# Gate branch first, then pooling branch, in the first stage of a streaming encoder kernel on eight cores

## The chip, the cores and the metric

The kernel runs on the 8 cores of one Trainium2 chip. Every core runs the same program on its own data, and nothing is exchanged between cores. The metric is the device time in microseconds of the slowest core. Each core has TensorE (matmuls, results in 8 PSUM banks), VectorE, ScalarE, GpSimd and SyncE, each with its own queue of instructions worked off in order, and 16 DMA engines that all queues share. Below, `PE`, `DVE`, `ACT`, `POOL` and `SP` are these five engines in the profile's rows; `PEld` is TensorE's weight load.

## What is computed

One encoder layer with two parallel token mixers on the same normalised input, cut to its core:

```python
h = rmsnorm(x, norm_g)
a, g_a, u, v, g_b, r_a, r_b = split(h @ w_in)          # 512,512,512,512,512,1024,1024 columns
# branch A: trailing-window mean minus the token, windows 2/4/8/16 on four channel groups
pa  = pool_mix(a, previous 15 rows)                    # cumulative-sum form
pa  = einsum('blgc,gcd->blgd', pa, w_pool) * pool_scale
y_a = (silu(g_a) * pa) @ w_a
# branch B: layer-normalised v, mixed over 128 positions per group, gated by u
v_hat = layernorm(v, ln_g, ln_b)
y_b = (silu(g_b) * u * (w_s v_hat + b_s)) @ w_b
y = rmsnorm(x + (sigmoid(r_a) * y_a + sigmoid(r_b) * y_b) @ w_o, final_g)
```

There are 4 prompt streams of 8192 rows and 32 sample streams of 64 rows, 1024 channels. The pooling state and `v_hat` of the sample rows are outputs too.

## The kernel before

Each core has 4096 prompt rows, in 8 tiles of 512 rows, and 256 sample rows, one tile `"s"`. The first stage works on prompt tile 0 and the sample tile together, because the weights are still arriving from memory then; prompt tiles 1 to 7 follow one by one, each with the same steps.

The parts of a tile are groups `g` of 128 channels. `h` is held transposed (`hT`), and a group is 8 matmuls over the 1024 input channels into one PSUM bank: 512 columns wide for a prompt tile, 256 for the sample tile (`win_group`, L410).

- The gate branch (`"B"`) of group g is `gate_groups` on TensorE: the gate `gb`, then `u`. ScalarE makes the SiLU of `gb` (`b_gate`, L679), VectorE multiplies `u` into it (`u_gate`, L896). `z_group` (L460) mixes the normalised `v` over positions, and VectorE's `spatial` (L906, L911) adds the bias and multiplies, into `s_bf`. SiLU results have two buffers, so `b_gate` of g=2 and 3 waits for `spatial` of g-2.
- The pooling branch (`"A"`) of group g is `pool_groups`: for the prompt tile first `carry_in` (L435, the 16 rows before the tile), then `a` and its gate `ga`. ScalarE copies `a` out of PSUM (`a_copy`, L665 and L661) and makes the SiLU of `ga` (`a_gate`, L672). For the prompt tile VectorE makes the g+1 window sums (`window_sums`, L856), the mean (L874), the repair of the first 16 rows (L862, L865), the carry for the next tile (L867) and the gated result (`pool_gate`, L891). For the sample tile GpSimd makes the sums (`sample_sums`, L1092 and L1101), and VectorE only the mean and the gate, where `PAIR_MEAN` says so. `a` of the sample tile has one buffer, `tmp[9]`: its `a_copy` waits for the mean of the sample group before, which stands in ScalarE's queue ahead of all that follows. The group order of the branch is 0, 1, 3, 2.
- `w_pool` is multiplied into the `a` columns of `w_in` on the chip: `fold(h)` (L421) is 16 matmuls into four banks for groups 2h and 2h+1, and the four banks are cast back into `Win`, banks 1 and 3 by ScalarE (L711) and 0 and 2 by VectorE (L885). The first group that reads the folded weights waits for these copies (`fold_ready`, called in `carry_in` and in `win_group`).

The first stage is a list written out by hand, `PAIR`: (branch, `"p"` or `"s"`, g), worked through in the same order by TensorE, ScalarE and VectorE. `PAIR_Z` says after which entry which `z_group` and `spatial` stand, `PAIR_MEAN` where VectorE takes the sample tile's mean and gate, and `PAIR_FOLD` ahead of which entry `fold(h)` and its copies stand. Ahead of the list stand the transposes, `v` of both tiles and the gate branch's `gb` and `u` of prompt groups 0 and 1. At entry 0 two small products follow: `b2` (L561, for the bias) and `tails` (L566, the sample streams' earlier rows), the latter copied out by ScalarE (L767). Behind the list come `merge_groups` (L410, L473, L481): for output block j first `ra` and `rb`, then `ya`, which at j=0 waits for all four `fad` signals of the tile (the pooling branch's results), then `yb`.

Banks are taken in rotation, the next of 8 for each group; TensorE waits when the bank's last reader isn't through.

The order of the weight loads is the list `ORDER` on GpSimd's queue. `load_weights(n)` issues its next n entries between GpSimd's other work; `Wp` stands for two loads (`cp` and `Wp`), `("WaT", h)` is what `fold(h)` reads. SyncE's queue holds the loads of `xh`, the tables and the bias, and then, behind a wait for `fold(1)`, `ln_g` and `ln_b`; then, behind a wait for the last weight, the next tile's rows.

Of the kernel before, what the change touches and what calls it, by code (L numbers as in the profile page):

```python
# [21 lines left out]
C_A, C_GA, C_U, C_V, C_GB, C_RA, C_RB = 0, 512, 1024, 1536, 2048, 2560, 3584  # L22
# [23 lines left out]
class Counting:  # L46


    def _same(self, *args, **kwargs):
# [7 lines left out]

PAIR = (("B", "s", 0), ("B", "s", 1), ("A", "p", 0), ("A", "s", 0), ("A", "p", 1), ("B", "p", 2), ("A", "s", 1),  # L60
        ("B", "s", 2), ("A", "p", 3), ("B", "p", 3), ("A", "s", 3), ("B", "s", 3), ("A", "p", 2), ("A", "s", 2))


PAIR_Z = {0: ("p", 0), 1: ("s", 0), 2: ("p", 1), 3: ("s", 1), 6: ("p", 2), 8: ("s", 2), 10: ("p", 3), 12: ("s", 3)}
PAIR_MEAN = {4: 0, 7: 1, 11: 3, 13: 2}
PAIR_FOLD = {0: 0, 6: 1}


def build_program(NT):
# [44 lines left out]
    with ExitStack() as st:  # L114
        def sb(name, shape, dt):
            return st.enter_context(nc.sbuf_tensor(name, list(shape), dt))
# [9 lines left out]
        Wp = sb("Wp", [P, 4, P], BF16)  # L126
# [30 lines left out]
        xs1 = Wof[:, 0:1024]  # L157
# [3 lines left out]
        WaT = Wof[:, 2048:4096].bitcast(BF16).rearrange("p (h g d) -> p h g d", h=2, g=2)  # L161
# [29 lines left out]
        def sum_of(t, i):  # L191
            return mgf[:, 1024 + 320 * (i % 2):1344 + 320 * (i % 2)] if t == "s" else tmp[2 + i % 2]
# [135 lines left out]
        def tensor_program(pe):  # L328
# [3 lines left out]
            def bank(key, emptied_by=None):  # L332

                i = n_groups[0] % 8
                n_groups[0] += 1
                if held[i] is not None:
                    by, k = held[i]
                    pe.wait_ge(*by.at(k))
                held[i] = emptied_by
                bank_of[key] = i  # L340
                return ps[i]
# [3 lines left out]
            def landed(*names):  # L345

                for name in names:
                    if name not in seen:
                        seen.add(name)
                        pe.wait_ge(*land[name].at(name))  # L350
# [63 lines left out]
            def fold(h):  # L414

                landed("Wp", ("WaT", h))
                for i in range(4):
                    b = bank(("fold", h, i), (folded if i % 2 else foldv, (h, i)))
                    for k in range(4):
                        kc, g = 2 * i + k // 2, k % 2  # L420
                        last = pe.matmul(out=b[:, k * P:(k + 1) * P], lhsT=WaT[:, h, g, kc * P:(kc + 1) * P],  # L421
                                         rhs=Wp[:, 2 * h + g, :], start=True, stop=True)
                    last.then_inc(*mm.next(("fold", h, i)))
# [15 lines left out]
            def pool_groups(t, g):  # L439
                if t == 0:  # L440
                    carry_in(g)
                win_group(("a", t, g), t, C_A + g * P, (acp, (t, g)))
                win_group(("ga", t, g), t, C_GA + g * P, (silu, ("ga", t, g)))

            def gate_groups(t, g, early=False):
                if not early:
                    win_group(("gb", t, g), t, C_GB + g * P, (silu, ("gb", t, g)))
                win_group(("u", t, g), t, C_U + g * P, (ugd, (t, g)))

            def z_group(t, g):  # L450
                b = bank(("z", t, g), (zbd, (t, g)))
                if g == 0:
                    if t in (0, "s"):
                        pe.wait_ge(*aset.at("WTs" if t == "s" else "WTp"))
                    if t == 0:
                        pe.wait_ge(*nrd.at((0, 0)))
                    pe.wait_ge(*nrm.at((t, subs_of(t) - 1)))
                n, W = n_of(t), WTs if t == "s" else WTp
                for s in range(subs_of(t)):
                    last = pe.matmul(out=b[:, s * P:(s + 1) * P], lhsT=n[:, s, g * P:(g + 1) * P], rhs=W[:, g, :],  # L460
                                     start=True, stop=True)
                last.then_inc(*mm.next(("z", t, g)))
# [83 lines left out]

            for i, (branch, which, g) in enumerate(PAIR):
                t = "s" if which == "s" else 0
                if i in PAIR_FOLD:
                    fold(PAIR_FOLD[i])  # L550
                if branch == "A":
                    if t == 0 and g == 0:
                        pe.wait_ge(*htc.at("h"))
                    pool_groups(t, g)
                else:
                    gate_groups(t, g)
                if i in PAIR_Z:
                    if i == 0:
                        b = bank("b2", (made, ("b2", 3)))
                        pe.wait_ge(*made.at("WT32"))  # L560
                        pe.matmul(out=b[:, :], lhsT=ones[:, :], rhs=WT32, start=True, stop=True).then_inc(  # L561
                            *mm.next("b2"))
                        b = bank("tails", (aset, "tails"))
                        landed("cp", "Wp")
                        for g4 in range(4):
                            last = pe.matmul(out=b[:, g4 * 64:(g4 + 1) * 64], lhsT=Wp[:, g4, :], rhs=cpb[:, g4, :],  # L566
                                             start=True, stop=True)
                        last.then_inc(*mm.next("tails"))
                    z_group("s" if PAIR_Z[i][0] == "s" else 0, PAIR_Z[i][1])
            for j in range(8):  # L570
# [33 lines left out]
        def scalar_program(act):  # L604
# [104 lines left out]
            def fold_copy(h, i):  # L709
                act.wait_ge(*mm.at(("fold", h, i)))  # L710
                act.activation(out=Win[:, h, 2 * i:2 * i + 2, :].rearrange("p k n -> p (k n)"),  # L711
                               in_=ps[bank_of["fold", h, i]][:, :], func=AF.Copy).then_inc(*folded.next((h, i)))
# [34 lines left out]

            for i, (branch, which, g) in enumerate(PAIR):
                t = "s" if which == "s" else 0
                if i in PAIR_FOLD:  # L750
                    fold_copy(PAIR_FOLD[i], 1)
                    fold_copy(PAIR_FOLD[i], 3)
                if branch == "A":

                    was = {0: None, 1: None, 3: 1, 2: 0}[g]
                    if t == 0:
                        carry_copy(g)
                        a_copy(t, g, *(() if was is None else ((car, (t, was)),)))
                    else:
                        last = {0: None, 1: 0, 3: 1, 2: 3}[g]  # L760
                        a_copy(t, g, *(() if last is None else ((mean, (t, last)),)))
                    a_gate(t, g, *(() if was is None else ((fad, (t, was)),)))
                else:
                    b_gate(t, g, *(((sd, (t, g - 2)),) if g >= 2 else ()))
                if i == 0:
                    act.wait_ge(*mm.at("tails"))
                    act.activation(out=tails[:, :, :], in_=ps[bank_of["tails"]][:, 0:256].rearrange(  # L767
                        "p (g l) -> p g l", g=4), func=AF.Copy).then_inc(*aset.next("tails"))
# [38 lines left out]
        def vector_program(dve):  # L807
# [169 lines left out]

            for i, (branch, which, g) in enumerate(PAIR):
                t = "s" if which == "s" else 0
                if i in PAIR_FOLD:  # L980
                    fold_copy(PAIR_FOLD[i], 0)
# [7 lines left out]
                if i == 0:  # L989
# [16 lines left out]
                    dve.wait_ge(*made.at(("invc", 3)))  # L1006
                if i in PAIR_Z:
                    spatial("s" if PAIR_Z[i][0] == "s" else 0, PAIR_Z[i][1])
                if i in PAIR_MEAN:
                    window_mean("s", PAIR_MEAN[i], sum_of("s", PAIR_MEAN[i]))  # L1010
                    pool_gate("s", PAIR_MEAN[i])
            for j in range(8):
# [31 lines left out]
        def gpsimd_program(pool):  # L1044
# [40 lines left out]
            def sample_sums(g, before):  # L1085
# [10 lines left out]
                for i in range(g + 1):  # L1096
                    k, dst = 1 << i, sum_of("s", i)
                    lo = H - w + 2 * k
                    if i > 0:
# [3 lines left out]
                    src = dst  # L1103


            ORDER = [C_V, ("x", 0, 2), ("x", 0, 3), C_V + 256, ("x", "s", 0), C_GB, "xs1", C_U, "Wp", ("WaT", 0), C_GA,
                     C_GB + 256, C_U + 256, ("WaT", 1), C_GA + 256]
            for i in range(4):
                ORDER += [C_RA + i * 256, C_RB + i * 256, ("Wa", i), ("Wb", i)]

            def load_weights(n):
                for _ in range(n):
                    w = ORDER.pop(0)
                    if w == "Wp":
# [37 lines left out]
            v_root("s", 1)  # L1152
            load_weights(len(ORDER))
            for s in range(2):
# [4 lines left out]
            before = None  # L1159
            for i, (branch, which, g) in enumerate(PAIR):  # L1160
                if branch == "A" and which == "s":
# [241 lines left out]
```

## Time and profile before

| | |
|---|---|
| time, median of 3 runs | 807.86 us (807.69 to 808.02) |
| the profiled execution's own time | 807.6 us |
| its span (core 5, the slowest; all cores 804.8 to 805.8) | 805.8 us |
| busy share of the span: PE, DVE, ACT, POOL | 98%, 61%, 34%, 16% |
| granted TensorE clock, 24 to 141 us, a share of full speed | 1.00 |
| mean busy share of the DMA engines in the first four of 40 slices of the span | 8, 9, 9 and 9 tenths |

A row of the timeline gives the start in us from the span's start, the length in us, the engine, the line of the kernel, the operation, what it writes and reads, and how many instructions are merged in it; in brackets the engine's idle time before it and what ended that. The end of a matmul is modelled and overlaps the next one's start by about 0.16 us, so the time that TensorE spends on a piece is read from start to start. VectorE's and ScalarE's instructions overlap their followers by up to 0.1 us in the same way. A DMA row gives the size and the time from its issue to its landing.

### The profile page before, as it was taken

How to read it: one execution, taken by the hardware profiler on the slowest of the kernel's cores; microseconds unless marked ns; L12 is line 12 of the kernel's file. 1: busy time of each engine (PE TensorE's matmuls, PEld its weight loads, DVE VectorE, ACT ScalarE, POOL GpSimd, SP SyncE). 2: the span in 40 equal slices, each digit the busy share in tenths (PEclk: the TensorE clock that was granted, in tenths of full speed). 3: DMA queues.
4: the chain of work that ended last, by engine and by line, in shares of the span. 5: the costliest groups of instructions: out<-in, count | busy, mean ns of one | idle time of the engine just before them, and what ended most of it. 6: DMA issues, size and time to landing. Idle time of an engine off the chain costs nothing.

```text
span 805.8 us, 12783 instructions; the slowest of 8 cores (804.8 to 805.8 us)
## 1 busy us (share of the span) xinstructions
PE 791.9 (98%) x4036; PEld 384.1 (48%) x4036; DVE 494.1 (61%) x798; ACT 277.1 (34%) x465; POOL 126.1 (16%) x301
## 2 busy tenths in 40 slices
PE   7999999999999999999999999999999999999996
PEld 3666448444444444444444444444444444444442
DVE  4677537668545855477545855477545855477445
ACT  4643224242423333242423333242423333242222
POOL 5643303120103000110103000110103000120001
PEclk9999999999999999999999999999999999999999
DMA  8999783660151503241151503342251503354002
GB/s 197 187 167 168 160 185 65 231 180 1 28 131 53 157 1 62 96 148 61 27 131 53 156 2 62 95 148 63 27 131 53 157 1 59 99 124 137 1 1 112
DMA packets 50121, 78.98 MB, mean 98 GB/s; under 512 B 31916, under 2 KB 32172, under 8 KB 49800
## 3 DMA queue, kind: packets, MB, share of 16 engines
q1 hardware_dynamic: 44870, 61.19, 26.9%
q0 software_dynamic: 5184, 16.98, 12.5%
q8 instruction: 34, 0.56, 0.3%
q14 instruction: 31, 0.25, 0.1%
q10 hardware_dynamic: 2, 0.00, 0.0%
HBM read 67.19 MB, written 18.50 MB: 106 GB/s over the span
## 4 chain that ended last, share of the span: by engine, by line
PE 95%; POOL 1%; DMA 1%; ACT 1%; issue 1%; DVE 1%; POOLq 0%; SPq 0%; DVEq 0%; ACTq 0%
PE ps L410 58%; PE ps L487 15%; PE ps L473 7%; PE ps L481 7%; PE ps L584 6%; PE ps L460 1%; DMA xr<-xp 1%; PE ps L398 1%; ACT junk L624 0%; POOL stats L1079 0%; DVE xn L826 0%; POOL stats L1063 0%; POOL stats L1082 0%; ACT hT L636 0%; PE ps L381 0%
## 5 line engine op out<-in xcount | busy, mean ns | idle before, releaser
L410 PE MATMUL ps<-hT,Win 128*128 128x512 bf16 (+1 forms) x2304 | 487.5, 367 | 0.0
L410 PEld LDWEIGHTS ps<-hT,Win 128*128 128x128 bf16 x2304 | 223.8, 98 | 237.6
L919 DVE TENSOR_TENSOR tmp<-ps,tmp 128x512 f32<-128x512 f32 (+1 forms) x144 | 95.1, 661 | 150.0 <-PE ps L473 125.4
L487 PE MATMUL ps<-Wo,mg 128*128 128x512 bf16 x512 | 111.8, 379 | 0.0
L691 ACT ACTIVATE tmp<-ps 128x512 f32<-128x512 f32 (+1 forms) x72 | 41.3, 574 | 144.4 <-PE ps L410 144.3
L1060 POOL TENSOR_SCALAR stats<-stats 128x1 f32<-128x1 f32 (+1 forms) x69 | 14.4, 209 | 456.3 <-ACT junk L624 287.1
L487 PEld LDWEIGHTS ps<-Wo,mg 128*128 128x128 bf16 x512 | 50.1, 98 | 60.2
L930 DVE TENSOR_TENSOR xr<-ps,xr 128x512 f32<-128x512 f32 x68 | 46.6, 689 | 46.2 <-PE ps L487 46.2
L473 PE MATMUL ps<-fa,Wa 128*128 128x512 bf16 x256 | 65.7, 379 | 0.0
L481 PE MATMUL ps<-s_bf,Wb 128*128 128x512 bf16 x256 | 65.7, 379 | 0.0
L856 DVE TENSOR_TENSOR tmp<-tmp 128x512 f32<-128x512 f32 (+4 forms) x80 | 55.7, 697 | 15.7 <-DVE tmp L848 5.5
L700 ACT ACTIVATE tmp<-ps 128x512 f32<-128x512 f32 (+1 forms) x72 | 41.2, 573 | 63.9 <-PE ps L410 63.8
L706 ACT ACTIVATE junk<-xr 128x1024 bf16<-128x1024 f32 x34 | 35.9, 1057 | 75.0 <-DVE xr L930 75.0
L936 DVE SCALAR_TENSOR_TENSOR xr<-xr,stats,fg_row 128x1024 f32<-128x1024 f32 x34 | 43.4, 1278 | 10.8 <-POOL stats L1063 10.8
L922 DVE TENSOR_TENSOR mg<-tmp 128x512 bf16<-128x512 f32 x64 | 45.3, 709 | 7.0 <-DVE tmp L919 0.5
L584 PE MATMUL ps<-Win,hT 128*128 128x512 bf16 x224 | 49.5, 379 | 0.0
L643 ACT ACTIVATE n_buf<-ps,stats 128x512 bf16<-128x512 f32 x31 | 24.1, 777 | 62.0 <-POOL stats L1082 62.0
L679 ACT ACTIVATE tmp<-ps 128x512 f32<-128x512 f32 x32 | 19.1, 596 | 76.0 <-DVE s_bf L911 45.7
L1063 POOL TENSOR_TENSOR stats<-stats,cols 128x1 f32<-128x1 f32 (+1 forms) x69 | 40.8, 591 | 10.5 <-POOL stats L1060 0.4
L481 PEld LDWEIGHTS ps<-s_bf,Wb 128*128 128x128 bf16 x256 | 25.0, 98 | 30.2
L473 PEld LDWEIGHTS ps<-fa,Wa 128*128 128x128 bf16 x256 | 25.0, 98 | 30.3 <-issue 0.3
L830 DVE SCALAR_TENSOR_TENSOR xn<-xr,stats,g_row 128x1024 bf16<-128x1024 f32 x29 | 37.1, 1279 | 0.6 <-PE ps L398 0.6
(114 smaller groups left out, 513.6 us busy)
## 6 DMA issues: line engine op xcount, KB each, us to landing
xr<-xp SPq DMA_DIRECT2D x62, 512.0 KB, 8.5
yp<-xr SPq DMA_DIRECT2D x32, 512.0 KB, 2.7
Win<-w_in POOLq DMA_DIRECT2D x16, 512.0 KB, 26.5
Wo<-w_o POOLq DMA_DIRECT2D x2, 1024.0 KB, 12.6
xr<-xp POOLq DMA_DIRECT2D x2, 512.0 KB, 11.3
Wo<-w_at POOLq DMA_DIRECT2D x2, 512.0 KB, 22.7
Wa<-w_a POOLq DMA_DIRECT2D x4, 256.0 KB, 35.8
Wb<-w_b POOLq DMA_DIRECT2D x4, 256.0 KB, 36.5
```

What stands on the lines that cost most here:

```text
L410: last = pe.matmul(out=b[:, 0:width(t)], lhsT=win_w(kc, c0), rhs=hT[t][:, kc, :], start=(kc == 0), stop=(kc == 7))
L473: last = pe.matmul(out=b[:, 0:width(t)], lhsT=quarter(Wa, kc, j), rhs=fa_of(t)[:, kc, :], start=(kc == 0), stop=(kc == 3))
L481: last = pe.matmul(out=b[:, 0:width(t)], lhsT=quarter(Wb, kc, j), rhs=s_of(t)[:, kc, :], start=(kc == 0), stop=(kc == 3))
L487: last = pe.matmul(out=b[:, :], lhsT=mg_of(t)[:, kc, s * P:(s + 1) * P], rhs=Wo[:, h, kc, :], start=(kc == 0), stop=(kc == 7))
L584: last = pe.matmul(out=b[:, :], lhsT=hT[t][:, kc, s * P:(s + 1) * P], rhs=Win[:, BLK_V:BLK_V + 2, kc, :], start=(kc == 0), stop=(kc == 7))
L691: act.activation(out=sa_of(t, j), in_=ps[bank_of["ra", t, j]][:, 0:width(t)], func=AF.Sigmoid).then_inc(*sig.next(("ra", t, j)))
L700: act.activation(out=sb_of(t, j), in_=ps[bank_of["rb", t, j]][:, 0:width(t)], func=AF.Sigmoid).then_inc(*sig.next(("rb", t, j)))
L856: dve.tensor_tensor(out=dst[:, lo:L], in0=src[:, lo:L], in1=src[:, lo - k:L - k], op=ALU.add).then_inc(*sums.next((t, g, i)))
L919: dve.tensor_tensor(out=slot, in0=ps[bank_of[key, t, j]][:, 0:n], in1=slot, op=ALU.mult).then_inc(*myd.next((key, t, j)))
L922: dve.tensor_tensor(out=mg_of(t)[:, j, :], in0=sa_of(t, j), in1=sb_of(t, j), op=ALU.add).then_inc(*mgd.next((t, j)))
L930: dve.tensor_tensor(out=x[:, h * 512:(h + 1) * 512], in0=ps[bank_of["o", t, s, h]][:, :], in1=x[:, h * 512:(h + 1) * 512], op=ALU.add).the ...
L936: dve.scalar_tensor_tensor(out=x[:, :], in0=x[:, :], scalar=o_stat((t, s), 2), in1=fg_row[:, :], op0=ALU.mult, op1=ALU.mult).then_inc(*yd. ...
```

## The change

The first stage's list is put in another order: the gate branch of prompt and sample tile for all groups comes first (entries 0 to 5), and the pooling branch behind it (entries 6 to 13). `z_group` follows entry by entry up to entry 7. The sample tile's means move to entries 8, 10, 12 and 13. `fold(0)` stands ahead of entry 6 and `fold(1)` ahead of entry 10; each is directly followed by a prompt pooling group that reads the weights it makes. The product `tails` and its copy move from entry 0 to entry 6; `b2` stays at entry 0. In `ORDER`, `C_GB + 256` and `C_U + 256` move ahead of `Wp`, `("WaT", 0)` and `C_GA`.

```diff
-PAIR = (("B", "s", 0), ("B", "s", 1), ("A", "p", 0), ("A", "s", 0), ("A", "p", 1), ("B", "p", 2), ("A", "s", 1),
-        ("B", "s", 2), ("A", "p", 3), ("B", "p", 3), ("A", "s", 3), ("B", "s", 3), ("A", "p", 2), ("A", "s", 2))
+PAIR = (("B", "s", 0), ("B", "s", 1), ("B", "p", 2), ("B", "s", 2), ("B", "p", 3), ("B", "s", 3), ("A", "p", 0),
+        ("A", "s", 0), ("A", "p", 1), ("A", "s", 1), ("A", "p", 3), ("A", "s", 3), ("A", "p", 2), ("A", "s", 2))
...
-PAIR_Z = {0: ("p", 0), 1: ("s", 0), 2: ("p", 1), 3: ("s", 1), 6: ("p", 2), 8: ("s", 2), 10: ("p", 3), 12: ("s", 3)}
-PAIR_MEAN = {4: 0, 7: 1, 11: 3, 13: 2}
-PAIR_FOLD = {0: 0, 6: 1}
+PAIR_Z = {0: ("p", 0), 1: ("s", 0), 2: ("p", 1), 3: ("s", 1), 4: ("p", 2), 5: ("s", 2), 6: ("p", 3), 7: ("s", 3)}
+PAIR_MEAN = {8: 0, 10: 1, 12: 3, 13: 2}
+PAIR_FOLD = {6: 0, 10: 1}
...
+                    if i == 6:
                         b = bank("tails", (aset, "tails"))
...
-                if i == 0:
+                if i == 6:
                     act.wait_ge(*mm.at("tails"))
...
-            ORDER = [C_V, ("x", 0, 2), ("x", 0, 3), C_V + 256, ("x", "s", 0), C_GB, "xs1", C_U, "Wp", ("WaT", 0), C_GA,
-                     C_GB + 256, C_U + 256, ("WaT", 1), C_GA + 256]
+            ORDER = [C_V, ("x", 0, 2), ("x", 0, 3), C_V + 256, ("x", "s", 0), C_GB, "xs1", C_U, C_GB + 256, C_U + 256,
+                     "Wp", ("WaT", 0), C_GA, ("WaT", 1), C_GA + 256]
```

## Rows read from the trace of the kernel before

**Rows 1.** The page: shares of the chain that ended last

```profile
PE 95%; POOL 1%; DMA 1%; ACT 1%; issue 1%; DVE 1%; POOLq 0%; SPq 0%; DVEq 0%; ACTq 0%
```

**Rows 2.** Timeline, TensorE, 0 to 40 us: start, length, work

```profile
13.49 1.33 PE L398 MATMUL ps<-Win,hT 128*128 128x256 bf16 x8
...
30.32 1.91 PE L398 MATMUL ps<-Win,hT 128*128 128x256 bf16 x16 [1.77 <-ACT hT L636]
...
38.09 0.62 PE L421 MATMUL ps<-Wp,Wo 128*128 128x128 bf16 x8
...
38.95 0.61 PE L421 MATMUL ps<-Wp,Wo 128*128 128x128 bf16 x8 [0.24 <-ACT Wo L646]
```

**Rows 3.** Timeline, TensorE, 40 to 83 us: the first stage's pieces

```profile
42.26 1.10 PE L561 MATMUL ps<-mg,ones 128*128 128x512 f32 x2 [0.95 <-ACT Wo L646]
...
43.30 0.39 PE L460 MATMUL ps<-WTp,n_buf 128*128 128x128 bf16 x4
43.53 1.91 PE L410 MATMUL ps<-hT,Win 128*128 128x256 bf16 x16
45.27 0.28 PE L460 MATMUL ps<-WTs,junk 128*128 128x128 bf16 x2
...
45.59 3.61 PE L410 MATMUL ps<-hT,Win 128*128 128x512 bf16 x16
...
58.23 1.06 PE L421 MATMUL ps<-Wp,Wo 128*128 128x128 bf16 x16
...
82.75 1.03 PE L473 MATMUL ps<-fa,Wa 128*128 128x512 bf16 x4
```

**Rows 4.** DMA issues between 8.5 and 9.2 us: KB, us to landing

```profile
Win<-w_in POOLq DMA_DIRECT2D x1, 512.0 KB, 19.3
```

**Rows 5.** DMA issues at 19.6 us: KB, us to landing

```profile
Win<-w_in POOLq DMA_DIRECT2D x1, 512.0 KB, 27.4
```

**Rows 6.** Timeline, GpSimd, 18 to 110 us: three loads issued

```profile
18.02 1.68 POOL L1046 DMA_DIRECT2D Win<-w_in  x3
```

**Rows 7.** Timeline, ScalarE, 18 to 110 us: copies out of PSUM

```profile
41.90 1.08 ACT L711 ACTIVATE Win<-ps 128x512 bf16<-128x512 f32 x2
...
47.58 0.60 ACT L665 ACTIVATE tmp<-ps 128x512 f32<-128x512 f32 x1 [1.56 <-PE ps L410]
```

**Rows 8.** Timeline, VectorE, 18 to 110 us: the first stage's pieces

```profile
43.43 0.42 DVE L896 TENSOR_TENSOR Wo<-ps,Wo 128x256 f32<-128x256 f32 x1 [3.25 <-PE ps L561]
...
47.45 0.42 DVE L896 TENSOR_TENSOR Wo<-ps,Wo 128x256 f32<-128x256 f32 x1
...
48.77 0.17 DVE L848 COPY tmp<-carry 128x16 f32<-128x16 f32 x1
...
55.48 1.49 DVE L856 TENSOR_TENSOR tmp<-tmp 128x514 f32<-128x514 f32 x2 [0.17 <-DVE tmp L848]
...
59.18 0.42 DVE L874 SCALAR_TENSOR_TENSOR mg<-mg,tmp 128x256 f32<-128x256 f32 x1
...
60.17 0.68 DVE L896 TENSOR_TENSOR tmp<-ps,tmp 128x512 f32<-128x512 f32 x1
60.77 1.28 DVE L885 CAST Win<-ps 128x512 bf16<-128x512 f32 x2
61.97 0.74 DVE L906 SCALAR_TENSOR_TENSOR tmp<-ps,cols,B 128x512 f32<-128x512 f32 x1
...
63.49 0.42 DVE L896 TENSOR_TENSOR Wo<-ps,Wo 128x256 f32<-128x256 f32 x1
...
77.16 2.29 DVE L856 TENSOR_TENSOR tmp<-tmp 128x518 f32<-128x518 f32 x3 [0.17 <-DVE tmp L848]
79.56 0.95 DVE L874 SCALAR_TENSOR_TENSOR tmp<-tmp 128x512 f32<-128x512 f32 x1
```

**Rows 9.** Timeline, GpSimd, 79.2 to 80.7 us: sums of the sample tile

```profile
79.27 0.69 POOL L1101 TENSOR_TENSOR mg<-tmp 128x280 f32<-128x280 f32 x1 [2.00 <-ACT tmp L661]
...
80.10 0.90 POOL L1101 TENSOR_TENSOR mg<-mg 128x272 f32<-128x272 f32 x1
```

## The prediction, made before the changed kernel was run

> **What bounds the kernel now.** I read the chain of waits first: TensorE is 95% of it [rows 1], so a microsecond of its idle time is a microsecond of the result, and the change is worth what it does to TensorE's gaps; its work stays the same, instruction for instruction. Then TensorE's timeline of the first stage. The list starts with `fold(0)` at 38.09 [rows 2] and ends with the first `ya` at 82.75 [rows 3], 44.66 us. Between them the reader sees two gaps, 0.24 at 38.95 and 0.95 at 42.26 [rows 2, 3], both behind a bank that ScalarE still reads for the sample tile's `v`. From start to start the pieces are: 8 matmuls 512 wide 1.73 ((3.61 - 0.16)/2, the 0.16 being the modelled overlap), a pair of 256-wide groups 1.74 (43.53 to 45.27), z of the prompt 0.23 (43.30 to 43.53), z of the sample with the carry product 0.32 (45.27 to 45.59, which I split 0.12 and 0.20), `b2` with `tails` 1.04 (42.26 to 43.30, split 0.92 and 0.12), a fold 0.90 (1.06 - 0.16) [rows 3]. All of it: 2 folds 1.80, 8 sample entries 13.92, 2 prompt gate entries 6.92, 4 prompt pooling entries 14.64, z 1.40, `b2` and `tails` 1.04, the first `ra` and `rb` 3.46: 43.18. So the true idle time in the stage is 44.66 - 43.18 = 1.48 us, and that is all that can be won. VectorE and ScalarE do not hold TensorE up anywhere else in it.
>
> **Weights: hidden.** The loads from `C_U` to the old `C_U + 256` only change places among themselves. `C_U`, issued at 8.64, landed 19.3 later, at 27.9 [rows 4]; the last of them, issued at about 19.1, landed 27.4 later, at 46.5 [rows 5]. The same bytes in another order are all there by 46.5 again. First needs in the new order: `C_GB + 256` at 42.8 and `C_U + 256` at 44.6, now first and second of these loads, a quarter and half of the way from 27.9 to 46.5; `Wp` and `WaT` 0 at 53.9, `C_GA` at 58.7. None waits. GpSimd issues four loads instead of three in the turn at 18.02, one third of 1.68 more [rows 6], and one fewer in the turn before; its next work, the statistics of `v`, came at 21.1 and hides it. SyncE's wait for `fold(1)` ends about 10 us later, which moves `ln_g` and `ln_b`; their reader stands behind the first merge, more than 20 us on. The next tile's rows hang on the last weight, whose bytes and place stay. If this cover failed, one megabyte more to wait for is about 4 us (18.6 us over some four and a half loads).
>
> **Entries 0 to 5: the two gaps go.** With `fold(0)` away, the four banks it took shift the rotation: `gb` of entry 0 starts at 38.09, and `b2` gets a bank that ScalarE has left before it starts. TensorE: entry 0 is 1.74 + 0.92 + 0.23, to 40.98; entry 1, 1.86, to 42.84; entry 2, 3.46 + 0.23, to 46.53; entry 3 to 48.39, entry 4 to 52.08, entry 5 to 53.94. Each bank's last reader is through by then.
> VectorE: ScalarE's first SiLU can take the place of the fold copies at 41.90 [rows 7], so VectorE starts at about 42.4 instead of 43.43. Its pieces [rows 8]: `u_gate`, B2, the reciprocal counts and z of prompt group 0 take 4.02 (43.43 to 47.45), a sample entry 1.32 (47.45 to 48.77), a prompt `u_gate` 0.60 and `spatial` 1.52 (60.17 to 60.77, 61.97 to 63.49). So: 46.42, 47.74, 49.86, 51.18; entry 4 waits for `u` of group 3 (51.85): 51.95 + 2.12 = 54.07; entry 5: 55.39.
>
> **Entry 6: first new stall.** In the order of before other groups stood between each fold and its first reader; now `carry_in` waits directly behind `fold(0)`. TensorE has issued it by 53.94 + 0.90 = 54.84. VectorE casts its two banks behind entry 5: 55.39 + 1.20 (60.77 to 61.97 [rows 8]) and the tail, 56.7. TensorE goes on at 56.8: 1.95 us idle. ScalarE's two casts, 1.08 [rows 7], end earlier.
>
> **Entry 10: second.** TensorE: `a` of group 0 done at 58.73, entry 6 at 60.81, entry 7 at 62.67, `a` of group 1 at 64.60, entry 8 at 66.33, entry 9 at 68.07, `fold(1)` issued at 68.97. `a` reaches VectorE 0.96 after TensorE's end (copy at 47.58, 0.26 behind the end of its group, plus 0.60 and 0.1 [rows 7]). The window sums and gate of group 1 take 3.70 (55.48 to 59.18); a sum is 0.80 (77.16 to 79.56 is three), so group 0 is 2.90, group 2 without contention 4.50, group 3 5.30; a sample mean and gate 0.99 (59.18 to 60.17) [rows 8]. VectorE: 59.69 + 2.90 = 62.59, z of prompt 3 64.11, z of sample 3 65.10, group 1 from 65.56 to 69.26, sample mean 0 to 70.25, casts of `fold(1)` to 71.53. ScalarE is no earlier: its `a_copy` of sample 1 waits for that mean (69.7), and its casts stand behind. TensorE goes on at 71.65: 2.7 us idle.
>
> **The first `ya`: third.** `a` of group 3 done at 73.58; VectorE 74.54 + 5.30 = 79.84; the sample mean 1 at 80.3 and its gate at 80.9. Now a chain through ScalarE: `a_copy` of sample 3 waits for that mean and `a_gate` for that gate, and `a_copy` of prompt group 2, whose matmuls ended at 78.98, stands behind both: done at about 82.0. Group 2's sums start at 82.1 and at 4.50 end at 86.6. But GpSimd makes the four sums of sample group 3 in this time. The rows show what two such instructions do to each other: VectorE's mean at 79.56 took 0.95 instead of about 0.75 beside GpSimd's sum of 79.27, and GpSimd's next, at 80.10, 0.90 instead of about 0.65 [rows 8, 9]: they take turns. About three sums of GpSimd each hold VectorE for some 0.55: +1.6, to 88.2. TensorE has `ra` and `rb` done at 85.91 and waits with `ya` until 88.3: 2.4 idle. The bounds of this term are 0 and four whole sums, 2.6.
> The Trainium skill (SBUF — State Buffer, "SBUF: two separate sides") says that VectorE with two SBUF inputs and GpSimd share one port pair as an exclusive lock, held for a whole instruction. By that rule the sum would come near the upper bound, some +2.6; by a plain sharing in proportion, as the merged durations of the same stretch would suggest, about +1.2. The 0.95 and 0.90 side by side agree with turns.
>
> **Behind it.** The sample mean of group 3 now stands at entry 12 and that of group 2 at 13, with GpSimd's three sums between: VectorE begins the merges about 5 us behind `ya`. The bank of that `ya` is asked for again only after eight groups, 10.4 us, so TensorE does not wait; ScalarE's table load, now late too, lies in the same cover. From there TensorE runs without gaps as before, so the shift stays whole to the end: nothing there waits for something fixed in time.
>
> **Sum.** Stalls 1.95 + 2.7 + 2.4 = 7.05, less 1.48 removed: +5.6; by times, `ya` at 88.3 instead of 82.75, +5.5. The profiled execution took 807.6 (span 805.8); 807.6 + 5.5 = 813.1. The median of the runs is 0.26 above it: 813.4.
>
> **Rivals.** (1) TensorE's clock falls in a stall. At 13.49 eight matmuls took 1.33 where sixteen of the same take 1.91 at 30.32: the low level's tail. The longest gap that the high one survives in the rows is the 1.77 at 30.32 [rows 2]; the new ones are 1.95, 2.7 and 2.4, all longer. A fall costs the time of what is then computed once more: at least one group, 1.73, perhaps two. Time 815 to 817. Against it: the gaps are hardly longer than the one survived. The Trainium skill (TensorE: Matmul & The Clock Gate, "Part 1: The HAM clock gate") lets idleness take the clock back to 1.2 GHz; the trace shows only the climb. (2) VectorE is not behind: B2 or the entries go faster than my pieces, each fold wait is only the copies behind the last matmul (a cast can't begin before its bank's matmuls end, and one takes some 0.6 to 0.7; so about 0.9 past the fold's issue), 0.9 twice, and `ya` waits about 1.5: +3.3 - 1.5, some 809.5. Against it: the pieces are rows of this very work. (3) The other side: the fold copies end before TensorE asks and `fad` is there in time, so that only the removed 1.48 is left: 806.4. It decides at 54.84 and 68.97: the casts would have to be through by then, VectorE about 2 and 2.6 us earlier than summed. For it: VectorE has spare time in the stage. Against it: a cast cannot begin before its fold. (4) A weight is late after all, at entry 2: +4 on top, 817.
>
> **How the numbers follow.** The forecast, with its own range of 811.7 (no contention) to 814.7 (four whole sums, ends rounded outward): 0.70. Rival 1: 0.09. Rival 2 with what lies between it and the forecast: 0.14. Rival 3: 0.03. Rival 4: 0.04. A range of 810.3 to 815.8 holds the forecast, most of rival 2 and the lower part of rival 1. A difference under 0.2% (1.6 us) can't be told from none: slower by more is the forecast, rivals 1 and 4 and most of 2, 0.94; within 0.03; faster 0.03.
>
> **What would show it.** TensorE without a gap from 38.1 to about 54.8; then three gaps, before the carry product of group 0 and of group 3, released by VectorE's or ScalarE's cast, near 2.0 and 2.7, and before the first `ya`, released by VectorE's gate of group 2, near 2.4; `ya` near 88.3; the granted clock 1.00 across them; GpSimd's sums beside VectorE's at 82 to 86, both lengthened; no DMA as a releaser. A first gap of 0.9 says rival 2; a gap in entries 2 or 3 says rival 4; a shift at `ya` other than that at the end would say that the rest isn't as rigid as I take it.

## The result, and the profile after

The changed kernel takes 816.88 us (median of 4 runs, 815.46 to 817.41) beside 807.87 (807.69 to 808.02) of the kernel before: ratio 1.0104, 95% interval 1.009 to 1.0117. It is slower, as forecast, but by 9.0 us where 5.5 were summed, and outside the range of 810.3 to 815.8. All times, ratios and spans here and below are of undisturbed executions; the few in which the cores of one die run the whole program at a clearly lower clock (903 to 973 us) are left out.

The page of after: the span, the engines' busy time and the granted clock in 40 slices.

```profile
span 815.6 us, 12711 instructions; the slowest of 8 cores (811.1 to 815.6 us)
PE 793.0 (97%) x3964; PEld 385.7 (47%) x4036; DVE 494.1 (61%) x798; ACT 276.3 (34%) x465; POOL 126.9 (16%) x301
PEclk9998999999999999999999999999999999999999
```

The page of before has this clock row:

```profile
PEclk9999999999999999999999999999999999999999
```

Every share is within a per cent of before. The one sign of a cause is the 8 in the fourth slice (61 to 82 us), where before has a 9: a slice of 20 us all but hides two short stretches at a lower clock. The view that splits the 9 us is the one of the cores, span and mean granted clock of each:

```profile
core 0: 813.0 us, clock 0.995
core 1: 811.1 us, clock 0.997
core 2: 812.7 us, clock 0.996
core 3: 813.1 us, clock 0.995
core 4: 812.9 us, clock 0.996
core 5: 814.2 us, clock 0.994
core 6: 815.6 us, clock 0.994
core 7: 811.1 us, clock 0.997
```

Before, the eight spans lay between 804.8 and 805.8; now they spread over 4.5 us. Cores 1 and 7 have the highest clock and the shortest spans. They took 804.8 and 805.8 before, so they lost 6.3 and 5.3; the two differ mostly by when they began, which is taken up below. The time is the span of the slowest core plus 1.8, before (807.6) as after (817.4).

**A core without a fall of the clock.** TensorE's timeline of core 1 from 28 to 95 us; the rows answer to those of the fold and of `ya` in [rows 2, 3]:

```profile
29.43 1.91 PE L398 MATMUL ps<-Win,hT 128*128 128x256 bf16 x16 [1.75 <-ACT hT L637]
...
37.20 1.92 PE L410 MATMUL ps<-hT,Win 128*128 128x256 bf16 x16
...
52.97 1.06 PE L421 MATMUL ps<-Wp,Wo 128*128 128x128 bf16 x16
56.15 0.34 PE L435 MATMUL ps<-hTh,Win 128*128 128x16 bf16 x8 [2.12 <-DVE Win L886]
...
71.21 0.34 PE L435 MATMUL ps<-hTh,Win 128*128 128x16 bf16 x8 [2.75 <-DVE Win L886]
...
87.97 1.02 PE L473 MATMUL ps<-fa,Wa 128*128 128x512 bf16 x4 [2.35 <-DVE fa L892]
```

The three waits stand where they were forecast, with the releasers forecast: VectorE's cast of the fold twice, VectorE's gate of group 2 once. They are 2.12, 2.75 and 2.35 long, forecast 1.95, 2.7 and 2.4. Nothing waits between the 1.75 and the first fold, and no DMA releases anything. `ya` starts 6.3 later than on core 1 of before (81.67). Counted from the first line of this view, which opens the dense part of the stage, it is 58.54 (87.97 - 29.43) beside 52.43 (82.75 - 30.32, [rows 2, 3]): the waits cost 6.1.

**The core that sets the time.** The same view of core 6, the slowest:

```profile
31.38 1.91 PE L398 MATMUL ps<-Win,hT 128*128 128x256 bf16 x16 [1.76 <-ACT hT L637]
...
58.09 0.35 PE L435 MATMUL ps<-hTh,Win 128*128 128x16 bf16 x8 [2.12 <-DVE Win L886]
...
58.51 5.08 PE L410 MATMUL ps<-hT,Win 128*128 128x512 bf16 x15
...
74.74 0.34 PE L435 MATMUL ps<-hTh,Win 128*128 128x16 bf16 x8 [2.65 <-DVE Win L886]
75.21 6.83 PE L410 MATMUL ps<-hT,Win 128*128 128x512 bf16 x31
...
92.58 1.02 PE L473 MATMUL ps<-fa,Wa 128*128 128x512 bf16 x4 [1.68 <-DVE fa L892]
```

Fifteen matmuls 512 wide take 5.08 behind the first wait, where sixteen take 3.61 in [rows 3]. The windows of 2 us in both stretches say why. Columns: the stretch, its length, busy time and instructions of PE, PEld, DVE, ACT and POOL, granted clock, DMA share, GB/s. Core 6:

```profile
60.00:62.00 2.00, 2.00 (x6) 0.76 (x5) 0.00 (x0) 0.34 (x1) 0.00 (x0) 0.50 1.11 186
76.00:78.00 2.00, 2.00 (x6) 0.75 (x5) 0.00 (x0) 0.00 (x0) 0.00 (x0) 0.50 1.02 200
```

and core 1, which behind the same wait of 2.12 keeps the full clock:

```profile
60.00:62.00 2.00, 2.00 (x26) 1.82 (x23) 1.69 (x6) 1.26 (x3) 0.43 (x2) 1.00 1.03 186
```

TensorE goes on at 1.2 instead of 2.4 GHz, and does in 2 us what takes one. From fold wait to fold wait core 6 takes 16.65 (74.74 - 58.09), core 1 15.06: one fall costs 1.59. From there to `ya` it is 17.84 against 16.76, only 1.08 more, as VectorE catches up while TensorE is slow (the wait is 1.68 instead of 2.35). Core 6 also came to the first fold wait 1.94 later than core 1, at full clock until then: its start is already 1.95 behind at 31.38. 1.94 + 1.59 + 1.08 = 4.61, the whole distance of the two `ya` (92.58 - 87.97), and of the spans (815.6 - 811.1 = 4.5).

After the first fold wait the clock fell on cores 0, 5 and 6, after the second on cores 2 to 6, after the wait for `ya` on none: 8 falls in 16 fold waits. Spans with one fall are 812.7 to 813.1, with two 814.2 and 815.6, without one 811.1. The cores also begin at different times, so a fall is priced from the start of the dense part to the end of the span: 781.7 without one, 782.9 to 783.3 with one, 784.0 and 784.2 with two. One fall costs 1.2 to 1.7, two cost 2.35 and 2.55.

With that the 9.8 between the two slowest cores (815.6 - 805.8) splits without a rest: core 6 began 1.06 later than core 5 of before (31.38 - 30.32), the waits took 6.11 (58.54 - 52.43) and the two falls 2.66 (92.58 - 31.38 - 58.54).

**VectorE and GpSimd.** VectorE's timeline of core 1, 80 to 86 us, answers to the sums at 77.16 in [rows 8]:

```profile
81.19 0.66 DVE L849 COPY tmp<-carry 128x16 f32<-128x16 f32 x1 [0.65 <-ACT carry L652]
82.02 3.41 DVE L857 TENSOR_TENSOR tmp<-tmp 128x518 f32<-128x518 f32 x3 [0.17 <-DVE tmp L849]
```

and GpSimd's, of the same core and time:

```profile
81.11 0.71 POOL L1102 TENSOR_TENSOR mg<-tmp 128x312 f32<-128x312 f32 x1 [0.20 <-POOL tmp L1093]
81.96 2.93 POOL L1102 TENSOR_TENSOR mg<-mg 128x304 f32<-128x304 f32 x3
```

The three window sums take 3.41 beside GpSimd's four (2.29 before), and the small carry copy 0.66 (0.17 in [rows 8]); it ends when GpSimd's first sum does. Together +1.6, the term as summed. The Trainium skill (SBUF — State Buffer, "SBUF: two separate sides") says that a GpSimd instruction holds the shared ports to its end and the other engine waits; worked out with four whole sums that came to 2.6. The copy that ends with the sum beside it agrees with waiting for a whole instruction, and the +1.6 with part of the four sums passing beside other work.

### The profile page after: what moved, and what is told of

Its sections match the earlier page's. It is cut to its first block, busy times and chain, and to the rows that moved or that the text cites. A ratio compares the mean times of both kernels' runs of the same rounds, so it can differ in the third digit from the quotient of the medians.

```text
span 815.6 us, 12711 instructions; the slowest of 8 cores (811.1 to 815.6 us)
## 1 busy us (share of the span) xinstructions
PE 793.0 (97%) x3964; PEld 385.7 (47%) x4036; DVE 494.1 (61%) x798; ACT 276.3 (34%) x465; POOL 126.9 (16%) x301
## 4 chain that ended last, share of the span: by engine, by line
PE 93%; DVE 3%; issue 2%; DMA 1%; ACT 1%; POOL 1%; POOLq 0%; DVEq 0%; SPq 0%; ACTq 0%
PE ps L410 55%; PE ps L487 14%; PE ps L473 7%; PE ps L481 7%; PE ps L585 6%; PE ps L398 1%; PE ps L460 1%; DVE tmp L857 1%; DMA xr<-xp 1%; DVE Win L886 0%; PE ps L354 0%; ACT hT L637 0%; DVE tmp L875 0%; PE ps L381 0%; POOL stats L1080 0%
## 5 line engine op out<-in xcount | busy, mean ns | idle before, releaser
L487 PE MATMUL ps<-Wo,mg 128*128 128x512 bf16 x496 | 109.8, 379 | 0.8
L692 ACT ACTIVATE tmp<-ps 128x512 f32<-128x512 f32 (+1 forms) x72 | 41.3, 573 | 142.1 <-PE ps L410 142.0
```

The source lines that it names most:

```text
L487: last = pe.matmul(out=b[:, :], lhsT=mg_of(t)[:, kc, s * P:(s + 1) * P], rhs=Wo[:, h, kc, :], start=(kc == 0), stop=(kc == 7))
L692: act.activation(out=sa_of(t, j), in_=ps[bank_of["ra", t, j]][:, 0:width(t)], func=AF.Sigmoid).then_inc(*sig.next(("ra", t, j)))
```

## The experiments

Theory A: the three waits cost what was summed, 5.5 to 6; the rest of the 9.0 is the clock that falls behind them, in nearly every execution on some of the eight cores. The rivals stand with each run. "Before" beside a time is the kernel before on the same chip.

### Fillers instead of idle time

Matmuls that nobody reads are put ahead of each of the three waits; they go into the bank that the waiting group clears when it starts.

```diff
+            def keep(b, n):
+                for _ in range(n):
+                    pe.matmul(out=b[:, :], lhsT=Win[:, BLK_V, 0, 0:P], rhs=Win[:, BLK_V:BLK_V + 2, 0, :], start=True,
+                              stop=True)
...
                 b = bank(("ci", g), (aset, ("ci", g)))
+                keep(b, {0: 8, 3: 11}.get(g, 0))
                 fold_ready(g // 2)
...
+                if t == 0 and j == 0:
+                    keep(b, 8)
                 if j == 0:
                     for g in range(4):
```

> The changed kernel with TensorE kept busy in its three new waits: 8 dummy matmuls (128x512, real weights as operands) ahead of the wait for fold(0)'s copies, 11 ahead of fold(1)'s, 8 ahead of the first ya. At 0.216 us each they last 1.7, 2.4 and 1.7 us, less than the waits of 2.12, 2.65 to 2.76 and 2.35, so they lengthen nothing. They write banks that the next group clears; the result is the same. Theory A (the waits cost 5.5 to 6 us by themselves, and the rest of the 9 comes from TensorE's clock falling to its lower level after the idle waits, on some cores once, on some twice, and the slowest core counts): no core shows a clock below 1.00 in 57 to 80 us, all spans near those of the two cores that kept the clock in the changed kernel, 811.1, the time 813.0 +- 0.4. Rival B (the rest comes from something else that is late on the slowest cores, a queue, a transfer or VectorE, and the low clock only goes with it): time 816 to 817, spans still spread over 811 to 816.

Measured: 814.43 (814.29 to 814.73, 6 runs) beside 808.53, ratio 1.0065 (1.0045 to 1.0086). The slowest and the fastest core:

```profile
core 0: 812.9 us, clock 0.998
...
core 2: 811.2 us, clock 0.997
```

TensorE of core 1, 55 to 90 us:

```profile
57.30 0.34 PE L441 MATMUL ps<-hTh,Win 128*128 128x16 bf16 x8 [0.39 <-DVE Win L894]
...
72.38 0.34 PE L441 MATMUL ps<-hTh,Win 128*128 128x16 bf16 x8 [0.39 <-DVE Win L894]
...
89.15 1.02 PE L481 MATMUL ps<-fa,Wa 128*128 128x512 bf16 x4 [0.62 <-DVE fa L900]
```

The distances are those of core 1 of after (15.08 and 16.77; there 15.06 and 16.76): the fillers shorten nothing of VectorE's work. The granted clock in the stage is 1.00 on all eight, and the spans lie within 1.7 us instead of 4.5. What is left of the spread is the start: from the start of the dense part every core needs 781.5 to 781.9, like the two of after that kept the clock, and the starts lie between 29.57 and 31.35. The other executions say the same. A mean clock of 0.996 or less, which exactly the six fallen cores of after have, stands on 23 of 32 cores in its four executions, on none of 48 in the six with fillers, and on 2 of 192 in the 24 of the kernel before.

So the waits are worth +5.9 (814.43 - 808.53), and the clock what is left: the ratios 1.0104 and 1.0065 lie 3.2 us apart, known to about 2 by the two intervals. The mechanism of A holds and B is out (it asked for 816 to 817). A's time of 812.6 to 813.4 was missed by 1.0, as it was set without the late start of the slowest core.

### Folds early, gate branch first

```diff
-PAIR_FOLD = {6: 0, 10: 1}
+PAIR_FOLD = {0: 0, 6: 1}
...
-            ORDER = [..., C_U, C_GB + 256, C_U + 256, "Wp", ("WaT", 0), C_GA, ...]
+            ORDER = [..., C_U, "Wp", ("WaT", 0), C_GB + 256, C_U + 256, C_GA, ...]
```

> The changed kernel with fold(0) back at entry 0 and fold(1) at entry 6, entries before their first readers (Wp and WaT 0 moved ahead of C_GB+256 in the loads so that they are there). The list stays gate branch first. Theory A (two of the three waits come from the folds' place alone): no wait at the folds' readers; VectorE then still ends group 2 late, the first ya at about 84 with a wait of 2 to 2.5, after which the clock may fall on some cores (+1.7 there): time 809 without a fall, 810.5 to 811 with one. Rival B (the pooling branch at the end is itself what costs, VectorE being the bound, so that the waits only gather at ya): the first ya stays near 87 to 88, time 813 or more.

Measured: 813.94 (813.57 to 814.99, 5 runs) beside 808.53, ratio 1.0062 (1.0043 to 1.0081). Core 0, where the clock held:

```profile
86.09 1.02 PE L473 MATMUL ps<-fa,Wa 128*128 128x512 bf16 x4 [3.41 <-DVE fa L892]
```

Both fold waits are gone, and the wait for `ya` grows to 3.41, more than theory A allowed (2 to 2.5), with `ya` between its 84 and the 87 of rival B: neither holds as it was put. VectorE waits for other engines only 2.0 us in the 31 between 54.3 and that gate. Its span is 809.1, +4.0 on core 0 of before, its `ya` +3.75. So most of the 6 is not the fold: with the pooling branch last, VectorE isn't done with its sums by then, and the late folds add some 2.3 (from the start of the dense part to `ya` 56.26 here, 58.54 in the changed kernel). The clock fell on cores 1 to 6 and held on core 7 too.

### One late fold

```diff
-PAIR_FOLD = {0: 0, 6: 1}
+PAIR_FOLD = {0: 0, 8: 1}
```

in the kernel before, so that `fold(1)` stands directly ahead of its first reader.

> The kernel before with one edit: fold(1) stands ahead of entry 8, directly before its first reader (carry_in of prompt group 3), instead of ahead of entry 6. Theory A: one wait of about 2.1 us there, behind VectorE's casts, +2 on each core; and if a single wait of this length is enough for the clock to fall on some cores, +1.7 more on these, so the time, that of the slowest of eight, is 811.5 to 812; with no fall 810. Rival B (waits of this kind are made good later, since TensorE meets VectorE again at the first ya): 808 to 808.5.

Measured: 812.63 (812.07 to 814.21, 10 runs) beside 808.53, ratio 1.0046 (1.0034 to 1.0058). TensorE and the windows of core 1, then the window of core 7, which had the same wait of 2.52; then TensorE of core 2, the slowest (812.6):

```profile
65.10 0.35 PE L435 MATMUL ps<-hTh,Win 128*128 128x16 bf16 x8 [2.52 <-DVE Win L885]
```

```profile
55.00:70.00 15.00, 12.48 (x88) 7.54 (x87) 9.58 (x19) 3.83 (x9) 1.71 (x4) 0.89 1.04 183
```

```profile
55.00:70.00 15.00, 12.48 (x98) 7.94 (x97) 10.63 (x21) 4.42 (x10) 1.71 (x4) 1.00 1.05 178
```

```profile
67.81 0.36 PE L435 MATMUL ps<-hTh,Win 128*128 128x16 bf16 x8 [3.60 <-DVE Win L885]
```

One wait of 2.5, and the time rises by 4.1. In 15 us core 1 gets 88 matmuls done and core 7 98. The clock fell on three of the six cores that waited 2.52 (1, 3, 5) and on both that waited 3.60 (0, 2). Core 7's span is 808.2, +2.4 on core 7 of before, or 2.7 counted from the start of the dense part: the wait alone. Cores 1 and 5, with the same wait and a fall, take 1.6 more. In all ten executions 2 to 7 of the eight cores have a mean clock of 0.996 or less. But the fall is not the whole of the other 1.4 to 1.7: the slowest core of this execution had both a fall and the longer wait of 3.60. Theory A's time with a fall (811.5 to 812) was passed by 0.6, and rival B's 808 to 808.5 is out.

### The same with fillers

Ten of the fillers above ahead of that one wait, 2.2 us at full clock.

> The kernel with one late fold (fold(1) ahead of entry 8 of the order of before), and 10 dummy matmuls, 2.16 us, in its one wait of 2.52. That kernel took 812.63 beside 808.53, with the clock fallen on some cores in every execution. Theory A (the wait is worth its length, and the rest is the clock): no core below 1.00 in the stage, all spans within 807.5 to 809, time 2.2 to 2.5 above before. Rival B (filling changes nothing): 4.1 above before, spans from 808 to 811.

Measured: 811.87 (810.68 to 812.66, 5 runs) beside 808.81, ratio 1.0034 (1.0021 to 1.0048). No core's clock fell in the profiled execution, and in none of the five is a core's mean clock below 0.997; seven cores' spans:

```profile
core 0: 810.4 us, clock 0.997
core 1: 808.0 us, clock 0.998
core 2: 808.1 us, clock 0.999
core 3: 808.2 us, clock 0.998
core 4: 808.1 us, clock 0.998
core 5: 808.7 us, clock 0.998
core 6: 808.8 us, clock 0.997
```

TensorE of core 0, the slowest:

```profile
39.76 0.61 PE L426 MATMUL ps<-Wp,Wo 128*128 128x128 bf16 x8 [1.22 <-ACT Wo L652]
...
67.26 0.35 PE L441 MATMUL ps<-hTh,Win 128*128 128x16 bf16 x8 [1.45 <-DVE Win L891]
```

Cores that fell in the experiment before had 809.6 to 812.6. By the clock and by seven of the eight spans A is borne out; by the time it isn't: +3.1, where A had 2.2 to 2.5 and B 4.1, and the two intervals overlap. Core 0 sets it. It did not begin late (30.16) and did not fall, but waited 1.22 instead of 0.24 in `fold(0)`, and behind the fillers still 1.45, where the others have 0.36 to 0.38: VectorE is later there. So by the time alone what the clock costs in the kernel with one late fold stays open.

### The order of the loads

First the new `ORDER` alone, in the kernel before:

```diff
-            ORDER = [..., C_U, "Wp", ("WaT", 0), C_GA, C_GB + 256, C_U + 256, ("WaT", 1), C_GA + 256]
+            ORDER = [..., C_U, C_GB + 256, C_U + 256, "Wp", ("WaT", 0), C_GA, ("WaT", 1), C_GA + 256]
```

> The kernel before with the new order of weight loads alone. The prediction took the landings to go with the place in the queue: WaT 0 then lands at about 42 to 43.5 instead of 33.1, and fold(0), still at entry 0, waits for it from 38.1: 4 to 5.5 us idle, released by that load. Nothing after it can make this good: time +4.5 to +6, with a fall of the clock on most cores 1.7 more: 813 to 816. Rival B (the loads' times depend on other queues more than on the place): WaT 0 lands before 40, time within 2 us of before.

Measured, one execution: 814.85 beside 808.81, inside theory A's 813 to 816. TensorE of core 0:

```profile
44.33 1.87 PE L421 MATMUL ps<-Wp,Wo 128*128 128x128 bf16 x16 [6.24 <-DMA Wo<-w_at]
```

The fold at entry 0 waits for its weight, 2.56 to 6.62 us by core. `WaT` 0, which landed at 33.1 in the kernel before (issued at 12.1, 21.0 on the way), is there at 41.3 to 44.5: one megabyte ahead of it in the queue costs 8.2 to 11.4. Then the reverse, the old `ORDER` in the changed kernel:

```diff
-            ORDER = [..., C_U, C_GB + 256, C_U + 256, "Wp", ("WaT", 0), C_GA, ("WaT", 1), C_GA + 256]
+            ORDER = [..., C_U, "Wp", ("WaT", 0), C_GA, C_GB + 256, C_U + 256, ("WaT", 1), C_GA + 256]
```

> The changed kernel with the old order of weight loads. Theory A (place in the queue): C_GB+256 lands at about 43.4 and C_U+256 at 46.5; TensorE waits 0.6 and some 1.3 us for them at entry 2; VectorE had about 1.4 us in hand there, so the first ya moves by 0.5 to 1.0 only: time 0.5 to 1 above the changed kernel, the wait behind fold(0) shorter than 2.12. Rival B: no wait at entry 2, time as changed.

Measured, one execution: 820.26 beside 808.81. TensorE of core 3:

```profile
42.98 1.89 PE L410 MATMUL ps<-hT,Win 128*128 128x512 bf16 x8 [0.40 <-DMA Win<-w_in]
...
47.02 1.89 PE L410 MATMUL ps<-hT,Win 128*128 128x512 bf16 x8 [2.15 <-DMA Win<-w_in]
```

The gate branch's weights are now late, by 2.55 here and 2.67 (1.15 + 1.52) on core 7. I had expected the fold waits to absorb most of it and 0.5 to 1 to be left. They stayed 2.12, 2.76 and 2.35, and the two cores that kept the clock ended at 814.5 and 814.6, +3.4 on after's 811.1. Of that 0.5 is their later start (29.95 and 29.90) and 2.9 the wait: each of the two pauses costs 0.16 more than it reads, as the modelled end of the matmul before it lies that much too late (2.55 + 0.32). VectorE is as late behind a late weight as TensorE, so nothing is absorbed. The new list and the new loads belong together, and with them the weights are hidden, as forecast by their places.

### Sample group 3 behind prompt group 2

In the changed kernel, the entries 11 and 12 exchanged, so that ScalarE's copies for prompt group 2 don't stand behind the sample tile's mean.

```diff
-        ("A", "s", 0), ("A", "p", 1), ("A", "s", 1), ("A", "p", 3), ("A", "s", 3), ("A", "p", 2), ("A", "s", 2))
+        ("A", "s", 0), ("A", "p", 1), ("A", "s", 1), ("A", "p", 3), ("A", "p", 2), ("A", "s", 3), ("A", "s", 2))
```

> The changed kernel with entries 11 and 12 exchanged: prompt group 2's pooling branch ahead of the sample tile's group 3, the means of the sample tile where they were. In the changed kernel ScalarE's copy of prompt group 2 stands behind the sample copy that waits for VectorE's mean and gate, and VectorE idled 0.65 us plus a lengthened copy before its sums. Theory A (that chain through ScalarE and GpSimd's sums beside VectorE's make part of the third wait): VectorE starts group 2's sums right behind the sample gate, the wait at the first ya falls from 2.35 to about 1.0, cores that keep the clock have spans of 809.7 to 810.2 instead of 811.1. Rival B (only VectorE's own work counts): the wait stays at 2.2 or more, spans of such cores at 811.

Measured, one execution: 816.27 beside 808.81. Core 0, the only one whose clock held:

```profile
87.80 1.02 PE L473 MATMUL ps<-fa,Wa 128*128 128x512 bf16 x4 [1.25 <-DVE fa L892]
```

From the first fold wait (57.02) to `ya` it takes 30.78 instead of 31.82. So about 1 us of the third wait was the chain through ScalarE with GpSimd's turns. The time shows little of it: cores 1, 3, 4 and 7 fell twice, at 813.6 to 814.4.

### The two old gaps alone

What was there to be won, 1.48, tried in the kernel before, by an order of banks written out for the stage:

```diff
-                i = n_groups[0] % 8
+                n = n_groups[0]
+                i = n % 8 if n < 22 else (6, 7, 1, 2)[n - 22] if n < 26 else (3, 0, 5, 6, 1, 7, 4, 2)[(n - 26) % 8]
```

> The kernel before with the order of PSUM banks written out from fold(0) on: fold(0) takes banks 6, 7, 1, 2 and the groups after it cycle 3, 0, 5, 6, 1, 7, 4, 2, so that the two banks with the sample tile's v (0 and 4) come later. Nothing else changes. Theory A (the 1.48 us of idle time before are the wait for those two banks, and VectorE has room to follow): the gaps at 38.95 and 42.26 go, a gap of about 0.35 behind a cast of ScalarE may stand instead, the first ya is at 81.8 to 82.0: time 806.9 to 807.2. Rival B (VectorE's gate of group 2 ended at 82.49, only 0.26 before it was asked for, so the gain comes back as a wait at ya): 807.7 to 807.9.

Measured: 808.33 (807.96 to 809.6, 10 runs) beside 808.53, ratio 0.9994 (0.9982 to 1.0007). The gaps of 0.24 and 0.95 in [rows 2, 3] are gone; in TensorE's timeline of core 0 stand two others, the first behind a cast of ScalarE, the second behind VectorE:

```profile
41.89 1.91 PE L411 MATMUL ps<-hT,Win 128*128 128x256 bf16 x16 [0.53 <-ACT Win L712]
...
60.07 1.91 PE L411 MATMUL ps<-hT,Win 128*128 128x256 bf16 x16 [0.45 <-DVE tmp L897]
```

Then, on top, all four casts of `fold(0)` on VectorE, so that ScalarE's SiLU comes sooner:

```diff
-                    fold_copy(PAIR_FOLD[i], 1)
-                    fold_copy(PAIR_FOLD[i], 3)
+                    if PAIR_FOLD[i]:
+                        fold_copy(PAIR_FOLD[i], 1)
+                        fold_copy(PAIR_FOLD[i], 3)
...
-                    fold_copy(PAIR_FOLD[i], 0)
-                    fold_copy(PAIR_FOLD[i], 2)
+                    for k in (0, 2) if PAIR_FOLD[i] else range(4):
+                        fold_copy(PAIR_FOLD[i], k)
```

> The kernel before with the written-out bank order (banks 6, 7, 1, 2 for fold(0), then the cycle 3, 0, 5, 6, 1, 7, 4, 2), and with all four casts of fold(0) on VectorE, which idled 3.26 us after its two; ScalarE's first SiLU then stands 1.08 us earlier. With the bank order alone two gaps of 0.53 (behind ScalarE's cast) and 0.45 (behind VectorE's product) stood instead of 0.24 and 0.95. Theory A (VectorE's late start, behind ScalarE's two casts, paces the stage; with it earlier by 0.9 to 1.0 the bank order pays): both gaps at or below 0.1, the first ya 1.2 to 1.5 earlier than before, time 1.0 to 1.4 us (0.12 to 0.17%) below before. Rival B (something else late in the stage holds the first ya where it is, the gate of group 2 above all, which had 0.26 in hand): less than 0.4 us below before.

Measured: 808.85 (807.54 to 810.76, 11 runs) beside 808.87, ratio 1.0002 (0.9993 to 1.0011). Core 3:

```profile
61.18 1.91 PE L411 MATMUL ps<-hT,Win 128*128 128x256 bf16 x16 [0.95 <-DVE tmp L899]
```

The front has no gap any more, and 0.95 comes back at 61, where a bank still holds `u` for VectorE. Neither run can be told from the kernel before. In the traces, from the start of the dense part to `ya`, it is 52.15 and 51.95 beside 52.43: 0.3 and 0.5 are won of the 1.48. Most of what is taken from TensorE's two gaps comes back further on, as a wait for ScalarE's cast in one run and for VectorE in both, so they were mostly not free to be won. That VectorE paces this stage already in the kernel before fits this, but is not shown by itself.

## Why the prediction was right in its waits and wrong in its time

- **Entries 0 to 5 without a gap:** right. From `gb` of entry 0 to the fold's issue 15.77 (core 1, 52.97 - 37.20, the start of `gb`), forecast 15.85.
- **The three waits:** right. From `gb` of entry 0 to `ya` core 1 takes 50.77, forecast 50.21 (88.3 - 38.09); the 0.56 too little is 0.24, 0.21 and 0.11 by stretch. VectorE's summed pieces held; its sum beside GpSimd too. The fillers confirm the total, +5.9 against +5.6; from start to `ya` the trace has 6.1.
- **The weights hidden:** right, and shown by its reverse (old loads: 2.55 and 2.67 of waiting). The price of a failed cover was wrong: 18.6 us over four and a half loads of 512 KB [rows 4, 5] is about 4 us for half a megabyte, not for one, and `WaT` 0 came 8.2 to 11.4 later behind one.
- **The rest rigid:** right. Core 1 is 6.3 later at `ya` and 6.3 longer in span.
- **Rival 3's reason, that VectorE has spare time in the stage:** wrong. The page's 61% is over the whole span. Folds early leave 3.41 of wait, and the two bank orders win 0.3 and 0.5 of 1.48 in the trace and nothing that the time shows.
- **The step that failed is the clock, which the sum put at nothing and the chances at 0.09 (rival 1).** The runs showed 2.66 of it on the slowest core, and some 3 in the time. Rival 1 had the mechanism and the place right. Its price was a little high, "at least one group, 1.73, perhaps two" against 1.2 to 1.7 for one fall, and that its 815 to 817 holds the 816.88 is in part luck: two falls and 0.5 more of waits made up for it, with a core that began late. It got a chance of 0.09, because the new waits are "hardly longer than the one survived". Two errors stand in that. The comparison ran the wrong way: no wait of the rows was longer than 1.77 and survived (core 7 of the same trace has one of 1.85), so nothing spoke for the clock at 1.95 and more. And the chance was set for one core, while the time is that of the slowest of eight. In the profiled execution each fold wait brought a fall with a chance of about a half (8 of 16); were they independent, all sixteen would pass in one execution of 65,000, and with one fold wait on eight cores in one of 256. The forecast of 813.4 asked for just that. The executions agree: none of the four of the changed kernel and none of the ten with one late fold has all eight cores above 0.996. The same count gives the size: of eight cores some fall twice (here two), and the slowest of them sets the time.
- **What remains:** 816.88 - 807.87 = 9.0 is some 6 of waits and 3 of falls and of their coincidence with a core that begins late. Why core 6 began 1.95 later than core 1 stays open; the change doesn't explain it, as starts of 31.0 and 31.1 stand also in the kernels with one late fold and with other banks, which keep the old order of loads.

The forecast also said that "the granted clock 1.00 across them" would show it right. That was the line to look at first, on every core: with it the page's core alone would have been enough to see the miss, but only the view of all cores shows that behind the same wait one core falls and another doesn't.

## What to carry to other kernels

Where a change puts a new wait into TensorE's stream, longer than the longest that the trace shows the clock to survive, count the fall as the expected case and not as a rival, and price it for the slowest of all cores that run the kernel: the wait, plus one or two groups at half the clock. If the wait can't be avoided, a few matmuls into the bank about to be cleared keep the clock (816.9 to 814.4 here); better is to leave other groups between a copy and its first reader, as the order of before did. And an engine with 61% over the span can be the one that paces a stage: sum its pieces between two fixed points, as was done here, before calling a gap of another engine slack.

## What the runs showed of the hardware

- How often the clock fell behind a wait of TensorE, in the profiled executions: 2.12 us on 13 of 24 cores (3, 4 and 6 of 8 in three kernels), 2.52 or 2.53 on 3 of 6, 2.65 to 2.76 on 17 of 24 (5, 7 and 5 of 8), 3.41 on 6 of 8, 3.60 on 2 of 2, and behind the load of the loads' order alone on 7 of 8 (2.56 to 6.62; not behind 2.83 on core 5). It never fell behind the wait at 30 us, up to 1.86, on any of 88 cores, nor behind the `ya` waits of 0.55 to 2.35 in the changed kernel and its two variants with three waits, 24 cores. So the wait's length is not all of it: 2.35 ahead of `ya`, no fall, 2.12 ahead of the carry product, 13 falls of 24. What else decides was not tested.
- The same wait on the same program falls on one core and not on its neighbour. The Trainium skill (TensorE: Matmul & The Clock Gate, "Part 1: The HAM clock gate") says that the window in which activity is watched runs freely and isn't reset by a kernel's start. Cores that differ behind an equal wait of 2.12 agree with that.
- The same load of `WaT` 0 was there between 41.3 and 44.5 us on the eight cores of one execution (the loads' order alone). By this one execution, an estimate: a weight that must not be late on any core needs some 3 us in hand beyond its landing on the fastest.
